# The norm's factor in a bank, column sums by TensorE, raw queries, and a tail shared with POOL in a two-block transformer kernel

**Profiler page.** The page is one execution under the profiler, slowest core; times in us unless marked ns, Lnnn a source line. Parts: engine busy times, 40 slices in busy tenths (PEclk is TensorE's granted clock), DMA queues, the critical chain, the costliest instruction groups (busy, mean ns, idle before and its releaser), DMA issues.

```text
span 2436.6 us, 28309 instructions
## 1 busy us (share of the span) xinstructions
PE 2340.7 (96%) x10676; PEld 1831.3 (75%) x10676; DVE 906.7 (37%) x1477; ACT 871.6 (36%) x1550; POOL 1027.3 (42%) x510
## 2 busy tenths in 40 slices
PE   7999999999989899999999999999999997999997
PEld 6888887877667688888867655577778875888886
DVE  5443324133422234443231566735421124333411
ACT  4222335155434432223322355635532234222333
POOL 3444458722352444444533422042344455444444
PEclk9999999999999999999998999999999998999998
DMA  4233334322121223323341111012123331233232
GB/s 172 95 95 96 94 95 152 108 70 74 48 75 47 73 91 97 101 90 95 100 139 42 59 37 34 14 61 61 48 88 97 92 98 53 94 96 101 79 100 90
DMA packets 76444, 204.12 MB, mean 84 GB/s; under 512 B 7232, under 2 KB 26176, under 8 KB 75968
## 3 DMA queue, kind: packets, MB, share of 16 engines
q1 hardware_dynamic: 72832, 191.92, 25.4%
q10 hardware_dynamic: 3520, 10.97, 1.2%
HBM read 199.71 MB, written 2.10 MB: 83 GB/s over the span
## 4 chain that ended last, share of the span: by engine, by line
PE 89%; DVE 6%; ACT 3%; POOL 1%; issue 1%; DMA 0%; ACTq 0%; DVEq 0%; POOLq 0%
PE bank L717 15%; PE bank L724 15%; PE bank L718 15%; PE bank L995 5%; PE bank L1217 3%; PE bank L1825 3%; PE bank L1826 3%; PE bank L1830 3%; PE bank L1492 3%; PE bank L1628 2%; PE bank L1554 2%; PE bank L1581 2%; PE bank L1563 1%; PE bank L1508 1%; PE bank L1642 1%; PE bank L1736 1%
## 5 line engine op out<-in xcount | busy, mean ns | idle before, releaser
L543 POOL TENSOR_TENSOR parts<-slot,parts 128x1024 fp32r<-128x1024 f32 (+3 forms) x322 | 702.4, 2181 | 874.3 <-ACT parts L1905 870.9
L717 PE MATMUL bank<-hhi,parts 128*128 128x512 f32 x1440 | 561.7, 390 | 6.3 <-POOL parts L543 3.6
L718 PE MATMUL bank<-hhi,parts 128*128 128x512 f32 x1440 | 560.4, 389 | 0.0
L1905 ACT ACTIVATE parts<-slot 128x1024 fp32r<-128x1024 f32 (+2 forms) x283 | 274.1, 969 | 791.6 <-PE bank L724 734.1
L724 PE MATMUL bank<-hlo,parts 128*128 128x512 f32 x1440 | 357.7, 390 | 0.1
L717 PEld LDWEIGHTS bank<-hhi,parts 128*128 128x128 f32 x1440 | 270.3, 188 | 67.8 <-issue 7.1
L724 PEld LDWEIGHTS bank<-hlo,parts 128*128 128x128 f32 x1440 | 270.4, 188 | 56.8 <-DVE hlo L2749 0.8
L718 PEld LDWEIGHTS bank<-hhi,parts 128*128 128x128 f32 x1440 | 270.3, 188 | 55.4
L537 POOL TENSOR_TENSOR parts<-slot,lanes 128x1024 fp32r<-128x1024 f32 x44 | 87.1, 1979 | 308.3 <-PE bank L1492 150.3
L2701 DVE TENSOR_TENSOR silu<-silu,rinv 128x512 f32<-128x512 f32 x66 | 151.9, 2301 | 60.4 <-ACT silu L1955 60.4
L2699 DVE TENSOR_TENSOR ex<-bank,rinv 128x512 f32<-128x512 f32 x66 | 45.5, 689 | 232.4 <-PE bank L724 229.0
(11 more groups left out here) (490 smaller groups left out, 3806.2 us busy)
## 6 DMA issues: line engine op xcount, KB each, us to landing
slot<-w SPq DMA_DIRECT2D x264, 512.0 KB, 3.5
slot<-w SPq DMA_DIRECT2D x88, 256.0 KB, 2.7
slot<-w SPq DMA_DIRECT2D x48, 448.0 KB, 3.3
hid<-w SPq DMA_DIRECT2D x8, 512.0 KB, 3.6
x<-xT ACTq DMA_DIRECT2D x4, 512.0 KB, 10.1
hid<-headtab ACTq DMA_DIRECT2D x8, 256.0 KB, 3.7
big<-cmpw ACTq DMA_DIRECT2D x1, 2048.0 KB, 9.6
hid<-w SPq DMA_DIRECT2D x8, 256.0 KB, 2.6
```

The costliest lines, as they stand in the source:

```text
L543: pool.tensor_tensor(low, w, high.bitcast(F32), ALU.subtract).then_inc(splits, 1)
L717: pe.matmul(out, high[:, k, :], mhi[:, k, :], start=(start and k == 0), stop=False)
L718: pe.matmul(out, low[:, k, :], mhi[:, k, :], start=False, stop=False)
L1905: act.activation(parts[nth % 2][:, 0, 0:kt, :], slot[j][:, 0:kt, :], ACT.Copy).then_inc(highs, 1)
```

**Old kernel.**

- time, median of 3 runs: 2442.51 us (2439.81 to 2445.6)
- profiled execution: its own time, its span: 2438.35 us, 2436.6 us
- granted TensorE clock, mean: 0.978
- PE busy: 2340.7 us (96%)
- DVE busy: 906.7 us (37%)
- ACT busy: 871.6 us (36%)
- POOL busy: 1027.3 us (42%)
- chain that ended last: PE 89%, DVE 6%, ACT 3%, POOL 1%, issue 1%

**Task.**

```python
def rms_norm(x, g):
    xf = x.astype(jnp.float32)
    y = xf * lax.rsqrt(jnp.mean(xf * xf, axis=-1, keepdims=True) + EPS)
    return (y * g.astype(jnp.float32)).astype(x.dtype)
...
def memory_attention(h, mem_n, w_q, w_kv, w_o, q_norm, k_norm):
    q = rms_norm((h @ w_q).reshape(b, s, MEM_HEADS, MEM_HEAD_DIM), q_norm)
...
        # first block
        x = x + hybrid_mixer(rms_norm(x, norm_mix[l]), ...)
        x = x + memory_attention(rms_norm(x, norm_mem_q[l]), rms_norm(mem, norm_mem_kv[l]), ...)
...
        # second block
        x = x + rmsnorm(y @ w_out[l], g_post_mix[l])
        h = rmsnorm(x, g_pre_ffn[l])
        gu = h @ w_ffn_in[l]
        gate, up = gu[..., :D_FF_2], gu[..., D_FF_2:]
        x = x + rmsnorm((jax.nn.silu(gate) * up) @ w_ffn_down[l], g_post_ffn[l])
```

**Change tried.** At memory's queries ScalarE rounds x times the norm's gain, without the factor, and TensorE starts on it; the queries' own norm absorbs the factor, by an epsilon term that uses x's mean square. At the third entrance (second block's feed-forward part) the factor of the norm stays in bank 7 and VectorE reads it there, its scaling runs five tiles ahead of its additions, the squares go to tiles of their own and TensorE sums all eight by columns in place of POOL's additions, and the two first panels are interleaved tile by tile. In the tail VectorE scales all eight tiles from bank 7, POOL adds the first four into x, and VectorE adds the last four after them.

```diff
--- before.py
+++ after.py
@@ -73,6 +73,7 @@
 
 NORM = dict(stats=1, free3=1, rcp=1, roots=1, spreads=1, h32s=KD, hhis=KD, hlos=KD)
 RAW = dict(stats=1, free3=1, rcp=1, roots=1, spreads=1, hhis=KD, hlos=KD)
+QUERY_RAW = dict(stats=1, free3=1, hhis=KD, hlos=KD)
 START = dict(squares=KD, gsums=KD - 2)
 CLEAR = dict(cleared=1)
 DOUBLE = dict(gsquares=KD, gsums=KD - 2)
@@ -80,12 +81,13 @@
 FFN_UP = dict(products=4, splits=4, highs=4, free0=2, free1=2, silus=2, gscaled=2)
 DOWN = len(CHUNKS) * KD
 LONGER = (KD, 3 * KD)
+TAIL = 4
 FFN_DOWN = dict(products=DOWN, splits=DOWN, highs=DOWN, hhis=KF, hlos=KF, squares=KD, sums=KD - 1,
                 longer=len(LONGER), **{f"free{b}": 1 for b in range(8)})
 OUT_X = dict(products=8, splits=8, highs=8, hhis=KD, hlos=KD, xs=8, squares=8, sums=8)
 OUT_Z = dict(products=8, splits=8, highs=8, hhis=KD, hlos=KD, free0=4, free1=4, squares=KD, sums=KD - 1)
-ADD_Z = dict(stats=1, free3=1, rcp=1, roots=1, spreads=1, dve=KD, xs=KD, squares=KD, sums=KD - 1, cleared=1)
-ADD_Z_LAST = dict(stats=1, free3=1, rcp=1, roots=1, spreads=1, dve=KD, xs=KD)
+ADD_Z = dict(stats=1, free3=1, free7=1, rcp=1, roots=1, spreads=1, dve=KD, xs=KD, squares=KD)
+ADD_Z_LAST = dict(stats=1, free3=1, free7=1, rcp=1, roots=1, spreads=1, dve=KD, xs=KD)
 MEM_NORM = dict(msums=1, stats=1, free3=1, rcp=1, rinv=1, mems=1)
 MIX = dict(products=36, splits=36, highs=36, free0=8, free1=8, free2=7, free3=2, free4=25, free5=25, free6=17, free7=9,
            strips=4, decays=4, scores=48, stats=17, spreads=16, sqs=16, rcp=16, rinv=16, normed=16, negmax=16, exps=32,
@@ -617,7 +619,7 @@
                 add_square(p - 30, p % 2)
             add_square(6, 0)
             n.past(MIX)
-            n.past(NORM)
+            n.past(QUERY_RAW)
             for p in range(10):
                 split(p, p % RING, "act" if p >= 2 else p - 1, load=1 + p // RING)
             for a in range(3):
@@ -660,15 +662,14 @@
                     pool.wait_ge(highs, n.at("highs", q + 1))
                     pool.tensor_tensor(low, slot[q][:, 0:kt, :], high.bitcast(F32), ALU.subtract).then_inc(splits, 1)
             out_product(OUT_Z)
-            clear_sum(1)
             ffn_split(0, n.at("highs"))
             ffn_split(1, n.at("highs"))
-            pool.wait_ge(cleared, n.at("cleared", 1))
-            for k in range(KD - 1):
-                add_square(k, k % 2)
             n.past(ADD_Z)
             n.past(RAW)
             ffn()
+            for k in range(TAIL):
+                pool.wait_ge(dves, n.at("dve", k + 1))
+                pool.tensor_tensor(x[:, k, :], x[:, k, :], big8[:, k, :], ALU.add).then_inc(xs, 1)
 
 
         @block.tensor
@@ -741,13 +742,13 @@
                 pe.wait_ge(msums, n.at("msums", 1))
                 stat(0, ones, ssum[:, 0:M])
 
-            def norm_columns(summed=None):
+            def norm_columns(summed=None, emptied_at=None):
 
                 if summed is None:
                     pe.wait_ge(sums, n.at("sums"))
                 else:
                     pe.wait_ge(gsums, summed)
-                emptied(3)
+                pe.wait_ge(free[3], n.at("free3") if emptied_at is None else emptied_at)
                 for t in range(TT):
                     pe.matmul(bank[3][:, t:t + 1], ssum[:, t * P:(t + 1) * P], ones[:, 0:1], start=(t == 0), stop=False,
                               skip_group_check=True)
@@ -787,10 +788,6 @@
                 for t in range(TT):
                     mm = pe.transpose(bank[3][:, t * P:(t + 1) * P], root_ms[:, t:t + 1].to_broadcast([P, P]), ident)
                 mm.then_inc(spreads, 1)
-
-            def norm():
-                norm_columns()
-                norm_spread()
 
             def raw_high(nth, each=None):
 
@@ -833,13 +830,36 @@
 
             def branches_turn():
 
-                raw_high(0)
-                raw_high(1)
-                n.past({name: ADD_Z[name] for name in ("squares", "sums", "cleared")})
-                norm_columns()
+                for u in range(2):
+                    pe.wait_ge(splits, n.at("splits", u + 1))
+                    emptied(u)
+                for k in range(KD):
+                    pe.wait_ge(hhis, n.at("hhis", k + 1))
+                    for u in range(2):
+                        high, low = (parts[u][:, c, k, :] for c in range(2))
+                        pe.matmul(bank[u][:, :], high, hhi[:, k, :], start=(k == 0), stop=False)
+                        pe.matmul(bank[u][:, :], low, hhi[:, k, :], start=False, stop=False)
+                emptied(3)
+                for k in range(KD):
+                    pe.wait_ge(squares, n.at("squares", k + 1))
+                    for t in range(TT):
+                        mm = pe.matmul(bank[3][:, t:t + 1], hid[:, k, t * P:(t + 1) * P], ones[:, 0:1],
+                                       start=(k == 0 and t == 0), stop=(k == KD - 1 and t == TT - 1),
+                                       skip_group_check=True)
+                mm.then_inc(stats, 1)
+                n.past({"squares": ADD_Z["squares"]})
                 raw_low(0)
                 norm_spread()
                 raw_low(1)
+
+            def norm_in_bank():
+
+                norm_columns()
+                pe.wait_ge(roots, n.at("roots", 1))
+                emptied(7)
+                for t in range(TT):
+                    mm = pe.transpose(bank[7][:, t * P:(t + 1) * P], root_ms[:, t:t + 1].to_broadcast([P, P]), ident)
+                mm.then_inc(spreads, 1)
 
             def ffn(first_half, memory=False):
 
@@ -1192,8 +1212,8 @@
             for p in range(30, 36):
                 dense(p, 0, 24)
             n.past(MIX)
-            norm()
-            n.past(NORM)
+            sums_read = n.at("free3")
+            n.past(QUERY_RAW)
 
 
             h_done = n.at("hlos")
@@ -1222,6 +1242,8 @@
             def query_sums(h):
 
                 pe.wait_ge(sqs, n.at("sqs", h + 1))
+                if h == 0:
+                    emptied(3)
                 pe.wait_ge(normed, n.at("normed", h))
                 for t in range(TT):
                     for c in range(2):
@@ -1290,10 +1312,14 @@
                     mm = pe.matmul(out, high[:, k, :], cross_low[:, k, :], start=False, stop=(k == 7))
                 mm.then_inc(products, 1)
 
-            for b in range(8):
+            for b in (0, 1, 2, 4, 5, 6, 7):
                 emptied(b)
-            query(0, 0, 24)
-            query(1, 0, 24)
+            pe.wait_ge(xs, n.at("xs"))
+            query(0, 0, 16)
+            query(1, 0, 16)
+            norm_columns(emptied_at=sums_read)
+            query(0, 16, 24)
+            query(1, 16, 24)
             for h in range(HEADS - 1):
                 a, b = 2 * h + 2, 2 * h + 3
                 query(a, 0, 3)
@@ -1837,11 +1863,10 @@
                 for q in range(6):
                     merge_panel(q)
             out_product(OUT_Z)
-            norm()
-            n.past({name: ADD_Z[name] for name in ("stats", "free3", "rcp", "roots", "spreads")})
-            n.past({name: ADD_Z[name] for name in ("dve", "xs")})
+            norm_in_bank()
+            n.past({name: ADD_Z[name] for name in ADD_Z if name != "squares"})
             ffn(branches_turn)
-            norm()
+            norm_in_bank()
             n.past(ADD_Z_LAST)
 
 
@@ -1880,11 +1905,15 @@
                 act.activation(warm[:, at:at + 1], ones[:, 0:1], ACT.Sqrt)
                 roots_ready[0] += 1
 
-            def column_root():
+            def column_root_made():
 
                 root_table()
                 act.wait_ge(rcp, n.at("rcp", 1))
                 act.activation(root_ms[:, 0:4], ms[:, 0:4], ACT.Sqrt).then_inc(roots, 1)
+
+            def column_root():
+
+                column_root_made()
                 act.wait_ge(spreads, n.at("spreads", 1))
                 copy(rinv[:, :], bank[3][:, :], 3)
 
@@ -1936,13 +1965,6 @@
 
             def raw_tile(k, g):
                 act.activation(hhi[:, k, :], x[:, k, :], ACT.Copy, scale=params[:, g + k:g + k + 1]).then_inc(hhis, 1)
-
-            def norm():
-                column_root()
-                for k in range(KD):
-                    act.wait_ge(h32s, n.at("h32s", k + 1))
-                    act.activation(hhi[:, k, :], h32[:, k, :], ACT.Copy).then_inc(hhis, 1)
-                n.past(NORM)
 
             def up_turn(last, first=False):
 
@@ -2246,10 +2268,16 @@
             for p in range(30, 36):
                 high_part(p, p % RING, p - 1, load=1 + p // RING)
                 x_square(p - 30)
-            for k in range(KD - 2, KD):
-                x_square(k)
+            x_square(KD - 2)
+            act.wait_ge(products, n.at("products", 36))
+            for k in range(KD):
+                if k == KD - 1:
+                    act.wait_ge(xs, n.at("xs", KD))
+                act.activation(hhi[:, k, :], x[:, k, :], ACT.Copy,
+                               scale=params[:, G_MEMQ + k:G_MEMQ + k + 1]).then_inc(hhis, 1)
```

(62 more changed lines are left out.)

**Estimate beforehand.** TensorE was taken to bound the kernel, starving at three entrances where a norm's factor or x must exist first. Gains of 6.7 + 5.5 + 2.3 = 14.5 us gave 2428 us, range 2421 to 2436.

**After the run.** About level: a run takes 0.25% less time than it did.

| | before | changed |
|---|---|---|
| time, median of 8 runs each | 2440.24 us (2437.74 to 2445.6) | 2434.95 us (2430.36 to 2436.78) |
| ratio, with its 95% interval | | 0.9975 (0.9965 to 0.9984) |
| profiled execution: its own time, its span | 2438.35 us, 2436.6 us | 2432.12 us, 2430.3 us |
| granted TensorE clock, mean | 0.978 | 0.980 |
| busy PE, DVE, ACT, POOL | 2340.7, 906.7, 871.6, 1027.3 us | 2345.8, 893.1, 869.0, 1021.5 us |

The change made the kernel 5.3 us (0.2%) faster, clear of the noise; the forecast was 14.5 us.

A forecast was written before the change was run, and what follows sets the result against it.

The forecast's parts named there:

- the third entrance: Second block's feed-forward part: ScalarE takes up the next panel near 2060.7 instead of 2067.4, a gain of 6.7 us.
- memory's queries: Queries start near 711.1 instead of 717.5; TensorE then idles 3 us before the third query; gain 5.5 us.
- the tail: VectorE's 16 steps (10.2 us) become 8, a wait for POOL's adds, and 4: 8.4 us, less the copy; gain 2.3 us.
- The factor in a bank: Third entrance: VectorE reads the factor from bank 7, 16 steps of 0.64 us; x done near 2046.7 instead of 2055.9.
- The 32 one-column sums: Third entrance: sums at 0.24 us each, 7.7 us against 2 us before, eating much of the gain.
- The sum: Whole kernel: 6.7 + 5.5 + 2.3 = 14.5 us gained, giving 2428 us.
- The slower outcome that was named: Half clock through third entrance's sums and both early queries, POOL slowing VectorE's tail adds: 2444 us; slower given 0.02.

The follow-up runs named there:

- the queries undone: The changed kernel with its whole part at memory's queries put back to the kernel before's; 2433.99 us, and 2433.94 us once more.

**Why the prediction was right in its mechanisms and wrong in its size.**

The forecast was 2428 us, from gains of 6.7 us at the third entrance, 5.5 us at memory's queries and 2.3 us in the tail. The kernel took 2434.95 us against 2440.24 before, 5.3 us less and not 14.5. The main cause: the traces show 9.2 us won at the three places, 3.5, 3.3 and 2.4 us, since of the 12.2 us forecast at the two entrances 5.4 went mostly to a TensorE clock that fell to half in and behind the new work. At the third entrance the 32 new sums and the eight low products behind them took 13.2 us, not 9.7. The other 3.9 us, between 9.2 us in the traces and 5.3 us in the medians, are explained only in part: two traces of the changed kernel lost 3.0 and 6.3 us in code that was not changed, where the clock had fallen to half; that a typical execution does so is not shown.

**The factor in a bank: right, though the row it was read from did not show it.** It was forecast that VectorE, with one operand in a bank, would no longer be held up by POOL. Six scalings took 4.04 us where two had taken 3.87, and x was complete at 2046.1 against a forecast of 2046.7 (2055.9 before). With POOL's additions back beside it, VectorE's six additions of SBUF operands took 9.84 us instead of 3.69. The Trainium skill, page "SBUF — State Buffer", section "Who interferes with whom", says that an instruction of VectorE with two SBUF inputs contends with one of GpSimd that reads SBUF, and one with at most one SBUF input outside the two-port modes does not. The traces agree: a product of two SBUF operands took 0.69 us with POOL idle and 2.48 beside a split, and 11 scalings from the bank that ran beside POOL took 0.74 to 0.75 us each, as did the five with POOL idle. The forecast took this from a mean of 688 ns for products with a bank operand, but 63 of those 66 had run with POOL idle.

**The 32 one-column sums: the step that failed at the third entrance.** TensorE now sums all eight tiles of squares over partitions, four products of one column for each tile. They were put at 0.24 us each, 7.7 us, with low products at the full clock behind them. They took 9.4 us, and the eight low products 3.76 us instead of 1.8 to 2: the granted clock fell from 1.00 to 0.50 while TensorE was shown busy without a gap. With 16 sums instead of 32 (half of the squares left out, and so a wrong factor) the entrance won 9.8 us, 6.3 us more, although 16 sums are worth 3.6 us at the full clock. With POOL adding the squares, as before, and all else changed, the clock stayed at 1.00 through sums and low products and the entrance won 7.85 us; so this part of the change costs 4.3 us here, and the whole kernel took 2431.55 us instead of 2434.95. Counted from VectorE's computation of the mean square at the head of this entrance, and against POOL's additions, the sums by TensorE let x be complete 6.2 us earlier and the high products end 3.9 us earlier, as VectorE's additions have no POOL beside them; but then the sums take 9.4 us instead of 1.7, and the low products run at half clock. Placing the sums between the low products made it worse (1.6 us lost, 2438.6 us): the clock fell after four tiles. The Trainium skill, page "TensorE: Matmul & The Clock Gate", section "What's actually happening", says that the clock follows how busy TensorE has been recently. A busy row without gaps was no guard here: the profile's row read 4.00 of 4.00 us in the stretches where the clock fell.

**Memory's queries: the wait was foreseen, its price was not; this is the second term that was mis-sized.** It was forecast that the third query would start 3 us after the second ended, as ScalarE and POOL prepare its panel only once the first query is read. The wait was 2.8 us. Two things were missed. The first query could not begin 1 us after the mixer's last product but 2 us, since POOL's split of its own panel ended only then, and its first products ran partly at half clock (0.58 in 716 to 720 us): the 32 high products took 9.0 us, not 8.4. And behind the wait the clock was at half: the next sums took 3.08 us instead of 1.95. The net gain was 3.3 us, not 5.5. The clock is the larger part of that miss: in one trace these instructions met a clock of 1.00 from 716 to 724 us, the sums behind the same wait took 1.95 us, and 5.5 us were won. That the forecast's number came out there is partly luck, for the old instructions too won 2.4 us in one trace against another, with a clock of 1.00 from 732 to 752 us. Moving the first query's eight low products ahead of the sums cut the wait to 1.06 us and raised the gain to 6.7 us; the kernel took 2429.5 us.

**The tail: right.** Eight scalings, then four additions behind POOL's four: 2.4 us won, 2.3 forecast, the same in all traces.

**The sum: wrong as a forecast of the median.** Gains at one place do not carry over one for one to the time of a whole execution. In one trace the changed kernel was 3.0 us late by 710 us, in another it lost 6.3 us between 872 and 2034 us, both in unchanged instructions. In the first the granted clock was 0.82 and 0.75 in 28 to 36 us, in the second 0.50 in 1590 to 1600 us, where the kernel before had 1.00. The lowest times roughly follow the traces: 2437.49 us before, 2428.25 us changed (19 runs), 9.2 us apart; 2431.98 us with the part at memory's queries put back (gains at the two other places 5.9 us), 2422.16 us with both edits together, POOL's sums and the first query's low products ahead (16.9 us). The medians do not: the kernel before lies 2.5 to 3.4 us above its lowest time (0.5 us in one series of ten), the queries undone 2 us, the changed kernel 5 to 6.7 us, both edits 8 us. With the part at memory's queries put back to the old order and all else changed the median was 2433.94 us, against 2433.44 for the changed kernel on the same chip: the 3.3 us that this part wins locally are hardly seen in the median.

**What stays open.** Whether the new entrance at the queries makes clock drops in the middle of the kernel (872 to 2034 us) more frequent, or whether this was chance: of the seven traces with it three lost 2.6 to 8.0 us there, of the four without it none did. Too few to tell; if it does, that would be why the part's gain is missing in the median. Open is also why the same instructions keep the full clock in one execution and not in another.

The slower outcome that was named, half clock through the sums and the early queries, did happen in part, but cost somewhat under half of the gains forecast at the two entrances (5.4 of 12.2 us) and not all.

**What to carry to other kernels.**

Cost a part that moves work to TensorE not by its busy time only: look whether the granted clock stays at 1.00 through and behind it, above all for runs of products with one column. Where two engines share a panel's preparation, the product that frees it should come first, ahead of small work that nobody waits for. And compare how far the same instruction is shifted in two traces with the whole times: a few us won at one place can be seen in the first and vanish in the second. Where the clock differs between two traces the first moves too: here the same instructions won 3.3 us in four traces and 5.5 us in a fifth.

**What the runs showed of the hardware that was not expected.**

- A run of 32 one-column sums brought the granted clock from 1.00 to 0.50 with TensorE shown busy throughout; 16 sums were followed by a fall too (0.69 in the 4 us behind), and two products of 512 columns between every four sums did not prevent it. Eight sums behind high products with gaps between them did not: 1.00 from 2044 to 2060 us. At memory's queries eight sums were followed by a fall, to 0.67 in the 4 us behind them in the kernel before.
- POOL's additions of 128 x 512 ran at 1.24 us each (four in 4.94 us) beside VectorE's scalings from a bank, and these at 0.67 us each (eight in 5.36 us).
- The same startup code ran at a granted clock of 1.00 in one execution and 0.50 to 0.55 from 24 to 32 us in another, which cost 5 us.
